# Adding the top-k mask of sparse attention with a matmul, and spreading the remainder products of an expert pass among its other products

**Profile.** One profiled execution on the slowest core, in us unless ns is written; L12 is line 12 of the kernel. 1 busy time (PEld: TensorE's weight loads), 2 busy tenths in 40 slices (PEclk: granted clock), 3 DMA queues, 4 the chain that ended last, 5 costly groups with the idle time before them and its releaser, 6 DMA issues.

```text
span 2193.0 us, 38971 instructions
## 1 busy us (share of the span) xinstructions
PE 2105.3 (96%) x15773; PEld 1914.1 (87%) x15773; DVE 947.9 (43%) x2179; ACT 652.8 (30%) x1252; POOL 269.1 (12%) x176
## 2 busy tenths in 40 slices
PE   5999999999999999999999999999999999999994
PEld 4777999777999999999888998868899999999993
DVE  4053943555443333334147804645423332344247
ACT  4323322331232122224234322322323322233223
POOL 1333432000000000001234431000020000000001
PEclk8999999989999999999999999979999999999997
DMA  9674231602242242223644230002578778987783
GB/s 312 233 249 146 77 96 39 197 1 72 85 125 73 71 119 78 78 67 97 239 142 131 83 96 1 15 17 87 163 248 281 259 248 280 284 275 253 264 302 104
DMA packets 276647, 328.27 MB, mean 150 GB/s; under 512 B 7806, under 2 KB 232716, under 8 KB 275964
## 3 DMA queue, kind: packets, MB, share of 16 engines
q1 hardware_dynamic: 268224, 303.41, 43.2%
q0 software_dynamic: 5632, 18.41, 2.6%
q10 hardware_dynamic: 2668, 4.71, 0.6%
HBM read 310.29 MB, written 26.16 MB: 153 GB/s over the span
## 4 chain that ended last, share of the span: by engine, by line
PE 91%; DVE 3%; DMA 2%; ACT 2%; issue 1%; POOL 0%; ACTq 0%; DVEq 0%; POOLq 0%; SPq 0%
PE ps L1436 18%; PE ps L1409 17%; PE ps L1085 15%; PE ps L1028 10%; PE ps L937 6%; PE ps L1421 5%; PE ps L1246 3%; PE ps L1232 3%; PE ps L957 2%; PE ps L1394 2%; PE ps L1210 2%; DMA slots<-in_w_in 1%; PE ps L1375 1%; PE ps L1178 1%; PE ps L1015 1%
## 5 line engine op out<-in xcount | busy, mean ns | idle before, releaser
L1085 PE MATMUL ps<-hH,slotsR 128*128 128x272 f32 x1536 | 293.0, 290 | 6.5 <-POOL slotsR L774 4.5
L1436 PE MATMUL ps<-hR,wR 128*128 128x272 f32 x2016 | 253.0, 288 | 1.8 <-DVE wR L2196 1.8
L1436 PEld LDWEIGHTS ps<-hR,wR 128*128 128x128 f32 x2016 | 252.7, 188 | 2.0 <-issue 2.0
L1085 PEld LDWEIGHTS ps<-hH,slotsR 128*128 128x128 f32 x1536 | 244.1, 190 | 7.6 <-POOL slotsR L774 4.9
L1085 PE MATMUL ps<-hL,slotsR 128*128 128x272 f32 x768 | 223.4, 291 | 0.0
L1409 PE MATMUL ps<-hg,slots 128*128 128x160 f32 x1536 | 212.6, 299 | 0.6 <-ACT hg L1741 0.6
L1409 PEld LDWEIGHTS ps<-hg,slots 128*128 128x128 f32 x1536 | 210.3, 190 | 1.4 <-issue 0.8
L2196 DVE TENSOR_TENSOR wR<-slots,wR 128x1024 fp32r<-128x1024 f32 (+1 forms) x76 | 82.3, 1084 | 246.0 <-ACT wR L1533 245.9
L2310 DVE TENSOR_TENSOR hidX<-ps,sgy 128x160 f32<-128x160 f32 x88 | 28.5, 324 | 333.1 <-PE ps L1409 280.3
L1028 PE MATMUL ps<-slotsR,hH 128*128 128x250 f32 (+1 forms) x608 | 170.9, 281 | 0.0
L1028 PE MATMUL ps<-wz,hH 128*128 128x250 f32 (+1 forms) x568 | 164.2, 289 | 4.6 <-DVE hL L1885 4.6
(11 more groups left out here) (390 smaller groups left out, 3582.4 us busy)
## 6 DMA issues: line engine op xcount, KB each, us to landing
w_more<-in_moe_w_down SPq DMA_DIRECT2D x32, 1024.0 KB, 5.2
slots<-in_w_in SPq DMA_DIRECT2D x24, 1024.0 KB, 5.2
slots<-in_moe_w_up SPq DMA_DIRECT2D x24, 1024.0 KB, 6.6
slots<-in_ada_w SPq DMA_DIRECT2D x19, 1024.0 KB, 7.2
slots<-in_w_in SPq DMA_DIRECT2D x18, 1000.0 KB, 6.3
slots<-in_moe_w_gate SPq DMA_DIRECT2D x16, 1024.0 KB, 6.9
w_more<-in_moe_w_gate SPq DMA_DIRECT2D x16, 1024.0 KB, 6.0
w_more<-in_moe_w_up SPq DMA_DIRECT2D x16, 1024.0 KB, 6.3
```

Of the source, the lines that this page charges most:

```text
L1085: last = mm(ps[:, 2 * out_pair + a, 0:HALF], w[:, c], r[:, n], start=(k == i == 0), stop=(k == KD - 1 and i == 2))
L1436: last = mm(ps[:, 2 * out_pair + h, 0:HALF], wR[:, buf, a, k * P:(k + 1) * P], rhs(k, b)[:, c], start=(first and k == 0 and i == 0), stop= ...
```

**Timings so far.**

| | us |
|---|---|
| median of 3 launches (2188.20 to 2194.83) | 2193.44 |
| the profiled launch | 2194.83 |
| its span | 2193.0 |
| TensorE matmul busy | 2105.3 (96%) |
| VectorE busy | 947.9 (43%) |
| ScalarE busy | 652.8 (30%) |
| mean granted TensorE clock | 0.967 |

**Reference program.**

```python
# branch A: attention over the selected keys, 6 heads, one shared key/value head
score = jnp.where(admissible[None], score, -jnp.inf)
top_val, top_idx = lax.top_k(score, n_sel)
logits = jnp.einsum('bqhd,bqkd->bqhk', qb, kg).astype(jnp.float32) * scale
p = jax.nn.softmax(logits, axis=-1)          # only the n_sel keys take part
...
# branch B: 6 heads, causal, logits + decay
...
# FFN of the second layer: top-2 of 8 experts
for e in range(N_EXPERTS):
    out = out + gate[:, e:e + 1] * ((jax.nn.silu(tok @ wg[e]) * (tok @ wu[e])) @ wd[e])
```

**Change tried.** Branch A: a third kind of matmul adds `amask` (bf16, as wide as the scores) to the scores in PSUM through the identity, and VectorE makes the maximum with the plain reduction that B has. Expert pass: the remainder products of the first 3 blocks are issued ahead of the gate and up products of the last block, the other 8 one by one, each ahead of the down units of the block three before it; VectorE makes the low parts of the first units ahead of its work on the last block, and copies the remainder's sum out after all low parts (in all passes but the last).

```diff
@@ -54,7 +54,7 @@
 MBLK, MSLOT = 18, 9
 DCOL = 512
 DUNITS = 2 * FB
-NHIGH = 8
+NHIGH, AHEAD = 8, 3
 AW = 512
 ADA_FIRST, ADA_LATER = 4, 8
 ADA_AT = [[4, 6, 9, 11, 14, 18, 21, 24, 28, 31, 34, 38], [6, 10, 14, 18, 23, 27, 31, 36]]
@@ -1243,14 +1243,13 @@
                             pe.wait_ge(p_ready, base + i - 2)
                         qT, kT = (aqP[h % 2][:, h // 2], akT) if m == 0 else (bqP[h % 2][:, h // 2], bkT[:, h // 2])
                         out = ps[0:r, i % 3, 0:w]
-                        first = mm(out, qT[:, tok(t)], kT[:, KCOL[t]:KCOL[t] + w], start=True, stop=(m == 0))
-                        if i == AH:
+                        first = mm(out, qT[:, tok(t)], kT[:, KCOL[t]:KCOL[t] + w], start=True, stop=False)
+                        if i == 0:
                             first.then_inc(block_begun, 1)
-                        if m:
-                            transpose_block(i - 2, 0)
-                            rest = 1
+                        transpose_block(i - 2, 0)
+                        rest = 1
                         if m == 0:
-                            last = first
+                            last = mm(out, identb[0:r, 0:r], amask[0:r, MOFF[t]:MOFF[t] + w], start=False, stop=True)
                         else:
                             mm(out, sel[0:3 * 32, h:h + 1].to_broadcast([3 * 32, r]), negcum3[:, KCOL[t]:KCOL[t] + w],
                                start=False, stop=False)
@@ -1397,6 +1396,9 @@
 
                         pe.wait_ge(hg_ready, n * 3 + 3)
                         for f in range(FB):
+                            if f == FB - 1:
+                                for k in range(AHEAD):
+                                    rest_product(k)
                             for w, (done, used) in enumerate(((g_done, e_silu), (u_done, e_hid))):
                                 b = f - f % 2 + w
                                 if f % 2 == 0:
@@ -1411,9 +1413,10 @@
                                 last.then_inc(done, 1)
                         if not final:
                             gather(n + 1)
-                        for k in range(FB):
-                            rest_product(k)
+
                         for u, (k, c) in enumerate(down_units(final)):
+                            if c == 0 and k + AHEAD < FB:
+                                rest_product(k + AHEAD)
                             pe.wait_ge(dn_split, n * DUNITS + u + 1)
                             slot, at = down_slot(k)
                             wh, wl = highR[:, u % NHIGH, :], wslotR[slot][:, at + c * DCOL:at + (c + 1) * DCOL]
@@ -1692,7 +1695,7 @@
                         act.wait_ge(pt_ready, base + i - 1)
                     if h == 0 and tm >= 2:
                         act.wait_ge(o_evac, NTM * L + tm - 1)
-                    A(probs[i % 2][0:r, 0:w], ps[0:r, i % 3, 0:w], ACT.Exp, bias=nmax[0:r, i % 12:i % 12 + 1], scale=1.0 if m else -1.0,
+                    A(probs[i % 2][0:r, 0:w], ps[0:r, i % 3, 0:w], ACT.Exp, bias=nmax[0:r, i % 12:i % 12 + 1],
                       accum_out=rsum[0:r, tm % 2, h:h + 1]).then_inc(p_ready, 1)
                     if i >= 5 and (i - 5) % AH == AH - 1:
                         ot_copy(i - 5)
@@ -2124,12 +2127,8 @@
                         t, m, h = items[i]
                         r = ROWS[t]
                         dve.wait_ge(s_ready, base + i + 1)
-                        out, low = ps[0:r, i % 3, 0:KW[t]], nmax[0:r, i % 12:i % 12 + 1]
-                        if m == 0:
-                            V.tensor_tensor_reduce(out, out, amask[0:r, MOFF[t]:MOFF[t] + KW[t]], -1.0, -LOWEST, ALU.add, ALU.min,
-                                                   accum_out=low).then_inc(mx_ready, 1)
-                        else:
-                            V.tensor_reduce(low, out, AX.X, ALU.max, negate=True).then_inc(mx_ready, 1)
+                        V.tensor_reduce(nmax[0:r, i % 12:i % 12 + 1], ps[0:r, i % 3, 0:KW[t]], AX.X, ALU.max, negate=True)\
+                            .then_inc(mx_ready, 1)
                     j = i - 2
                     if 0 <= j < NATT:
                         t, m, h = items[j]
@@ -2336,16 +2335,21 @@
                     with dve.Fori(0, before) as it:
                         ch.enter(it, 0, FB)
                         for f in range(FB):
+                            if f == FB - 1:
+                                for u in range(2 * AHEAD):
+                                    down_low(it, u, *down_units(False)[u])
                             hidden(it, f)
-                        for u in range(DUNITS):
+                        for u in range(2 * AHEAD, DUNITS):
                             down_low(it, u, *down_units(False)[u])
-                            if u == FB:
-                                rest_copy(it)
+                        rest_copy(it)
                     ch.after_loop(before, FB)
 
                     dve.wait_ge(rows_loaded, 48)
                     dve.wait_ge(xtok_ready, 2 * TILES)
                     for f in range(FB):
+                        if f == FB - 1:
+                            for u in range(AHEAD):
+                                down_low(before, u, *down_units(True)[u])
                         hidden(before, f)
                         t = f - 5
                         if 0 <= t < TILES:
@@ -2357,7 +2361,7 @@
                         dve.wait_ge(y_loaded[c][t], 16 if c else 32)
                         add_rows(t, slice(c * 512, (c + 1) * 512), gB).then_inc(acc_ready, 1)
 
-                    for u in range(DUNITS):
+                    for u in range(AHEAD, DUNITS):
                         down_low(before, u, *down_units(True)[u])
                         if u == FB:
                             rest_copy(before)
```

**Outcome.** Slower: a run takes 1.6% more time than it did.

The changed kernel takes 2225.74 us (median of 6 launches, 2223.34 to 2231.22) against 2193.03 for the kernel before in the same session: 32.7 us more, ratio 1.0156, 95% interval 1.0139 to 1.0173. It is slower, as forecast, but by twice the forecast 15 us, and outside the range of 2194 to 2222.

What follows compares the result with a forecast made beforehand. TensorE was taken to bound both the wide attention tiles and the expert passes. About +8 us for attention and +7 us for the experts gave 2208 us, range 2194 to 2222, with chance 0.78 for slower.

Steps and rivals of the forecast that it cites:

- TensorE bounds both places: Wide attention tiles and expert passes: TensorE never waits, so work taken from VectorE gains nothing and added TensorE work costs fully.
- filling and draining the array: Expert passes: about 0.15 to 0.2 us once per run of remainder matmuls; spread out, nine times a pass.
- that term: Expert passes: 8 more edges in each of 8 passes, perhaps 0.1 us each with some overlap, +7 us.
- +8 us: Attention: 60 added mask matmuls, 7.6 us streaming plus 3 us type changes, less perhaps 2 us in small tiles.
- streaming 17,280 columns: Attention mask matmuls: six heads, two layers, 1,440 columns over five tiles, at 0.44 ns a column, 7.6 us.
- the change of type: Attention branch A: each of an item's two bf16 matmuls costs about 0.05 us more, 3 us for 60.
- a shorter chain: Small attention tiles, where TensorE waits for VectorE and ScalarE: the shorter reduction gives back perhaps 2 us.
- The opposite outcome: Late attention tiles: fuller TensorE holds clock 1.0 instead of 0.67, saving up to 6.6 us a layer, about 2186 us; faster 0.10.

**Why the direction was right and the size was half of it.**

The main cause: each of the 8 expert passes now changes 9 times instead of once between matmuls of 128 stationary columns and groups of four with 32 stationary columns, and each such stay costs TensorE 0.34 us beyond the group's own work. That is 64 more stays and 21.7 us of the 32.7, and all of it counts, as TensorE has no idle time there (574.69 of 574.70 us busy). The other 11 us are the attention's: 7 to 9 us of work for the 60 mask matmuls, and a few us of granted clock.

- The prediction said that TensorE bounds both places, so that nothing taken from VectorE there pays. This held. VectorE was busy 7.4 us less, and the time still rose by what TensorE was busy more (32.0 us in the trace).
- It said that a group of remainder matmuls set alone costs more than one in a run, for filling and draining the array, on 64 more occasions. The place, the kind and the number of these costs were right; that they are the filling and draining is not shown by a run. What the trace shows is that a load of a stationary matrix begins 0.22 to 0.24 us ahead of its matmul among the down products, and 0.00 us ahead at each change into or out of such a group. With the attention part undone the kernel took 2213.12 us against 2191.16, with the expert stage at 574.7 against 553.0 us.
- **The step that failed is the size of that term: 0.1 us an occasion, 7 us in all; measured 0.34, 21.7 us.** (64 times 0.1 is 6.4; the sum took 7.) It was bounded by the length of a run of 11 groups, 4.89 us, less 4.7 us of pure streaming, 0.15 to 0.2 us, and then halved for overlap. The bound does not come out of its own figures: 256 columns at four times 0.44 ns are 0.45 us a group and 4.96 us for 11, more than the run took, so the run's length said nothing of the edges. And part of the cost falls on the matmuls next to the run: the last full-width one ahead of a group held the array 0.32 us and the first behind it 0.33 instead of 0.23. The trace of the kernel before had one of them in sight: 0.34 us from 1665.68 to 1666.02 for the first down matmul. Nothing overlapped.
- The count of occasions was right, and the price is the same for each to 0.01 us. With the last eight groups in two runs of four the stage was 16.2 us shorter for 48 occasions fewer; with the run of three split up it was 5.4 us longer for 16 more. The second also clears the switch between f32 and fp32r: its neighbours are f32, and the price is the same. The Trainium skill, "TensorEngine Tiling (Array Packing)", section "Key Properties", says that changing the tiling mode drains TensorE, while moving between tiles of a mode does not. These runs agree with it, at 0.34 us for going and coming back; that the array drains there is seen in no trace.
- Attention was given +8 us, all of it work at the clock as it was: 7.6 for streaming 17,280 columns, 3 for the change of type, less 2 from a shorter chain. As work this held. The two stages of the profiled launch grew by 17.2 us together, but 10.2 of that is clock (they stood at half clock for 30.7 us each instead of 20.5, and half of it is lost) and 7.0 work; in four kernels with this attention the work part was 7.0 to 8.6 us. With all launches multiplied by their mean clock, an estimate of the time at full clock, the attention part alone costs 9.3 us and the expert part alone 23.0; both at once cost 31.8.
- What the sum left out is the granted clock in the small tiles. With the mask matmul in the three wide tiles alone the stages grew by 5.9 us, of which about 5.5 are work (their columns and type changes were given about 7.9). With it in the sample tile and tile 0 alone they grew by 10.1 us, of which about 1.6 are work: the other 8.5 are a longer stretch at half clock.
- The opposite outcome had been told as a fuller TensorE holding the late tiles at full clock. (By its own terms, 2193.4 + 8 - 13.2, it gives 2188 us and not 2186.) It went the other way: layer 0's stretch at half clock went from 20.5 to 30.7 us, and the stage's mean clock from 0.90 to 0.86. How long the stretch is differs between traces of the same attention code: 30.7, 27.3, 27.3 and 27.3 us in layer 0 of the four kernels with all masks added by matmul, beginning between 472 and 478 us; 20.5 and 27.3 in two with the code of before, whose stages took 100.3 and 102.7 us.
- The rest of the kernel hid part of this. All other stages were 7.3 us shorter in the trace of the changed kernel, because they had 16 us fewer at half clock (8.0 us lost less). That loss varies by 17 us between the traces of this case, so this was luck. The attention's net 11 us lies near the forecast 8 partly by this luck; only the work, 7 to 9 us, was forecast for its right reason.

What stays open: which work in the small tiles lowers the granted clock, and why the stretch begins and ends where it does; and whether it is the change of shape as such or the load that is not ahead of its matmul that makes up the 0.34 us. The launches of one kernel lie within 3 to 15 us of each other, its expert stage repeated within 0.1 us from kernel to kernel: where a change touches one stage, the stage is the better measure.

**What to carry to other kernels.**

Matmuls that use a part of the array side by side should be issued in one run; spreading them as filler among full-width ones cost 0.34 us for each run here, which can only pay where TensorE would have waited; no run here tried such a place. To price a boundary, read the starts of the matmuls on both sides of it against their usual spacing, not the length of the run alone. Moving a reduction's mask to a matmul was a loss where TensorE bounds the stage, and in small tiles by more than its columns: one of 160 columns held the array 0.17 us, not the 0.07 that it streams, and the stretch at half clock grew. And before a difference between two stages or kernels is explained, multiply each time by its granted clock, and compare an item of a pipeline only with the same item: its neighbours, and what they cost, change along the pipeline.

**What the runs showed of the hardware that was not expected.**

Four matmuls of 32 stationary columns and 256 moving columns in f32 cost 0.44 us in a run and 0.78 alone (0.44 + 0.34), the same between fp32r and between f32 neighbours. The price repeated to 0.01 us over 16, 48 and 64 occasions. At each change into or out of such a group the load of the stationary matrix began 0.00 us ahead of its matmul, among full-width down products 0.22 to 0.24 us ahead.

The granted clock fell to 0.50 with TensorE shown busy in all of the window: 20.00 of 20 us at 0.50 from 481 to 501 us. Work was there, but of small tiles with 32 stationary columns or 128 keys; a busy TensorE by the profile is not one that keeps its clock.
